# Per-layer-input squares summed on VectorE with one ones-product a group, and v's inverse-root seed in one instruction

## The edit

Two edits. First, a function `gathered(ph)` names the P phases whose squares are summed as in D1, D2 and O: layer 0's both, and layer 1's half 0. There `sy2` of block 0 is written by ScalarE into the bank itself (after waiting for the bank's last readers), seven `fo` steps on VectorE add the others, the last into the SQY buffer, and a single `SY` with start and stop multiplies that by the ones. A SQY buffer is released by its `fo` and no longer by its `SY`. The `LAST` phase keeps its eight products a group. The planner no longer advances TensorE's planned time for products in gathered phases.

Second, `vrs` makes its seed, magic - (bits >> 1), in one instruction that multiplies the bits by -0.5 and adds the magic number, in place of a shift and a multiply-add; `step_us` has 1.8 for 2.0 for it.

```diff
@@ embed
-            late.append(("SY", ph, g, m))
-            if len(late) > 2:
-                P.pe(late[-3], mm_us(GROUPS[s][late[-3][2]][1]))
-                if late[-3][3] == KC - 1:
-                    P.ready[ph, late[-3][2]] = P.clock + 0.2
-            if m == 0:
+            if gathered(ph):
+                if m:
+                    P.put("dve", te + 1.6, ("fo", ph, g, m))
+                if m == KC - 1:
+                    P.put("pe", te + 3.2, ("SY", ph, g, m))
+                    P.ready[ph, g] = te + 3.6
+                else:
+                    pass
+            else:
+                late.append(("SY", ph, g, m))
+                if len(late) > 2:
+                    P.pe(late[-3], mm_us(GROUPS[s][late[-3][2]][1]))
+                    if late[-3][3] == KC - 1:
+                        P.ready[ph, late[-3][2]] = P.clock + 0.2
+            if m == 0 and gathered(ph):
+                P.take(("sy2", ph, g, 0), SBANK[s][g], *[("t" if final else "h", ph, g, k) for k in range(KC)])
+            elif m == 0:
                 P.take(("SY", ph, g, 0), SBANK[s][g], *[("t" if final else "h", ph, g, k) for k in range(KC)])
@@
+def gathered(ph):
+
+    return ph[1] == "P" and (ph[0] < L - 1 or ph[2] == 0)
@@ step_us
-"vrs": 2.0
+"vrs": 1.8
@@ assign
             elif kind == "sy2":
-                in_turn("SQY", NSQY, st, ("SY",) + key)
+                if gathered(key[0]) and key[2] < KC - 1:
+                    if key[2]:
+                        in_turn("SQY", NSQY, st, ("fo",) + key)
+                else:
+                    in_turn("SQY", NSQY, st, ("SY",) + key)
@@ tensor_program
-                if m == 0:
-                    pe.wait_ge(*P.before[st])
-                pe.wait_ge(("sy2", ph, g, m))
-                mm(sbank(ph, g), ONESB[:], SQY[buf["sy2", ph, g, m]][:, 0:n], start=m == 0, stop=m == KC - 1).then_inc(inc, 1)
+                if gathered(ph):
+                    pe.wait_ge(("fo", ph, g, m))
+                else:
+                    if m == 0:
+                        pe.wait_ge(*P.before[st])
+                    pe.wait_ge(("sy2", ph, g, m))
+                mm(sbank(ph, g), ONESB[:], SQY[buf["sy2", ph, g, m]][:, 0:n], start=m == 0 or gathered(ph), stop=m == KC - 1).then_inc(inc, 1)
@@ scalar_program
-                act.wait_ge(*prior[st])
                 act.wait_ge(("y2", ph, g, m))
-                eng.activation(out=SQY[buf[st]][:, 0:n], in_=Y(ph, g, m), func=AF.Square).then_inc(inc, 1)
+                if m == 0 and gathered(ph):
+                    act.wait_ge(*P.before[st])
+                    eng.activation(out=sbank(ph, g), in_=Y(ph, g, m), func=AF.Square).then_inc(inc, 1)
+                else:
+                    act.wait_ge(*prior[st])
+                    eng.activation(out=SQY[buf[st]][:, 0:n], in_=Y(ph, g, m), func=AF.Square).then_inc(inc, 1)
@@ vector_program
-                q = SQY[buf["sq", ph, g, m]][:, 0:n]
+                sq = "sy2" if name == "P" else "sq"
+                q = SQY[buf[sq, ph, g, m]][:, 0:n]
...
-                own(ts(out=IT, in0=VE.bitcast(I32), scalar1=1, scalar2=None, op0=ALU.logical_shift_right))
-                own(ts(out=IT, in0=IT, scalar1=-1.0, scalar2=1597463007.0, op0=ALU.mult, op1=ALU.add))
+                own(ts(out=IT, in0=VE.bitcast(I32), scalar1=-0.5, scalar2=1597463007.0, op0=ALU.mult, op1=ALU.add))
```

More of the change, by code:

```diff
@@ L451, in embed @@
             P.put("pool" if sy_pool(ph, m) else "act", te + 1.0, ("sy2", ph, g, m))
-            late.append(("SY", ph, g, m))
-            if len(late) > 2:
-                P.pe(late[-3], mm_us(GROUPS[s][late[-3][2]][1]))
-                if late[-3][3] == KC - 1:
-                    P.ready[ph, late[-3][2]] = P.clock + 0.2
-            if m == 0:
+            if gathered(ph):
[15 more added lines that the diff above has]
+            elif m == 0:
                 P.take(("SY", ph, g, 0), SBANK[s][g], *[("t" if final else "h", ph, g, k) for k in range(KC)])
         for i in (2, 1):
-            P.put("pe", P.clock + 3.6 - 0.4 * i, late[-i])
+            if late:
+                P.put("pe", P.clock + 3.6 - 0.4 * i, late[-i])
         for st in late[-2:]:
@@ L707, in step_us @@
         return {"t": stt, "h": stt, "y2": stt, "xa": 0.155 + n / 600.0, "glu": stt + (0.8 if nsa else 0.0), "fax": tt + (0.3 if nsa else 0.0),
-                "cva": 2 * stt, "lnm": 2 * tt + 0.3, "sps": stt + (0.25 if nsa else 0.0), "vst": 1.75, "vrs": 2.0, "vap": 1.5, "vn": 3.2, "chs": 3.0,
+                "cva": 2 * stt, "lnm": 2 * tt + 0.3, "sps": stt + (0.25 if nsa else 0.0), "vst": 1.75, "vrs": 1.8, "vap": 1.5, "vn": 3.2, "chs": 3.0,
                 "wsm": 3.0, "pads": 0.6}.get(kind, tt)
@@ L1602, in vector_program @@
                 n = GROUPS[s][g][1]
-                q = SQY[buf["sq", ph, g, m]][:, 0:n]
+                sq = "sy2" if name == "P" else "sq"
+                q = SQY[buf[sq, ph, g, m]][:, 0:n]
                 a = sbank(ph, g)
-                dve.wait_ge(("sq", ph, g, m))
+                dve.wait_ge((sq, ph, g, m))
                 if m == 1:
-                    dve.wait_ge(("sq", ph, g, 0))
+                    dve.wait_ge((sq, ph, g, 0))
                 else:
```

## The program it belongs to

```python
x = x + 0.5 * rms_norm(swiglu(rms_norm(x, f1_pre), f1_wg, f1_wu, f1_wd), f1_post)
h = rms_norm(x, m_pre);  z = h @ w_in            # split into a, b and c parts
y_a = a_b * conv3(a_c * a_val)
u = gelu(b_u);  v = layer_norm(gelu(b_v), b_lng, b_lnb)      # 4 heads of 128, per token
y_b = u * (tril(b_ws) @ v + b_bias)                          # per chunk of 128 tokens
y_c = silu(layer_norm(dwconv31(c_val * sigmoid(c_gate)) + c_cb, c_lng, c_lnb))
x = x + rms_norm(concat(y_a, y_b, y_c) @ w_out, m_post)
x = x + 0.5 * rms_norm(swiglu(rms_norm(x, f2_pre), f2_wg, f2_wu, f2_wd), f2_post)
gate = sigmoid(rms_norm(x, e_pre) @ e_wg)
x = x + rms_norm(gate * (p @ e_wp), e_post)                  # per-layer input
```

## The kernel as it stood

| | us |
|---|---|
| median of 3 runs | 2586.94 |
| lowest of them | 2585.25 |
| the profiled execution | 2589.79 |
| its span on core 3, the slowest | 2588.0 |
| spans of the 8 cores | 2576.9 to 2588.0 |

### Its profile

The page is one execution under the profiler, slowest core; times in us unless marked ns, Lnnn a source line. Parts: engine busy times, 40 slices in busy tenths (PEclk is TensorE's granted clock), DMA queues, the critical chain, the costliest instruction groups (busy, mean ns, idle before and its releaser), DMA issues.

```text
span 2588.0 us, 45635 instructions; the slowest of 8 cores (2576.9 to 2588.0 us)
## 1 busy us (share of the span) xinstructions
PE 2497.6 (97%) x15396; PEld 1397.5 (54%) x15396; DVE 1135.6 (44%) x2386; ACT 1088.5 (42%) x1989; POOL 677.2 (26%) x877
## 2 busy tenths in 40 slices
PE   7999999989999999999999999999899999999995
PEld 4666444555456664445566554445554666544543
DVE  3421721278773216226532654116776621442456
ACT  5312611386762126135422543127586512431344
POOL 1000400265550004013300431005546300310232
PEclk9999999999999999999999999999999999999998
DMA  9543444425345434455445544443335544444632
GB/s 198 96 89 67 81 77 71 81 44 86 55 83 91 78 69 82 74 86 94 78 79 83 109 82 78 79 70 63 67 66 75 90 74 73 75 82 74 133 65 82
DMA packets 66657, 212.25 MB, mean 82 GB/s; under 512 B 9952, under 2 KB 14976, under 8 KB 66400
## 3 DMA queue, kind: packets, MB, share of 16 engines
q0 software_dynamic: 53136, 189.84, 43.7%
q1 hardware_dynamic: 13296, 19.50, 2.6%
HBM read 390.47 MB, written 9.63 MB: 155 GB/s over the span
## 4 chain that ended last, share of the span: by engine, by line
PE 87%; ACT 3%; DVE 3%; issue 3%; DMA 2%; POOL 1%; SPq 0%; DVEq 0%; ACTq 0%; POOLq 0%
PE PS L1191 46%; PE PS L1201 23%; PE PS L1342 4%; PE PS L1331 4%; PE PS L1242 3%; PE PS L1290 2%; PE PS L1264 2%; DMA XS<-xG 1%; ACT L1365 1%; PE PS L1282 1%; PE PS L1352 1%; DVE HS L1652 1%; DMA HID<-ROWS 0%; PE PS L1225 0%; POOL HID L1826 0%
## 5 line engine op out<-in xcount | busy, mean ns | idle before, releaser
L1191 PE MATMUL PS<-HS,RING 128*128 128x512 bf16 (+2 forms) x7040 | 1240.0, 338 | 9.9 <-ACT TM L1385 5.4
L1191 PEld LDWEIGHTS PS<-HS,RING 128*128 128x128 bf16 x7040 | 688.3, 98 | 554.0 <-issue 18.0
L1201 PE MATMUL PS<-HID,RING 128*128 128x512 bf16 (+2 forms) x3520 | 617.8, 338 | 0.0
L1850 POOL DMA_DIRECT2D RING<-W x356 | 193.9, 545 | 1494.2 <-PE PS L1191 908.9
L1599 DVE TENSOR_TENSOR HID<-TM,PS 128x512 bf16<-128x512 f32 (+2 forms) x440 | 256.3, 584 | 693.4 <-PE PS L1191 681.5
L1385 ACT ACTIVATE TM<-PS 128x512 f32<-128x512 f32 (+2 forms) x440 | 225.5, 515 | 747.6 <-PE PS L1191 745.9
L1201 PEld LDWEIGHTS PS<-HID,RING 128*128 128x128 bf16 x3520 | 344.4, 98 | 269.7
L1858 POOL TENSOR_TENSOR XS<-XS,TB 128x512 f32<-128x512 f32 (+2 forms) x300 | 309.1, 1045 | 260.3 <-DVE TB L1627 257.3
L1610 DVE TENSOR_TENSOR PS<-SQY,PS 128x512 f32<-128x512 bf16 (+2 forms) x180 | 106.4, 591 | 384.3 <-ACT SQY L1396 383.5
L1396 ACT ACTIVATE SQY<-PS 128x512 bf16<-128x512 f32 (+2 forms) x210 | 108.1, 516 | 393.6 <-PE PS L1201 370.2
L1652 DVE SCALAR_TENSOR_TENSOR HS<-XS,VECT,PS 128x512 bf16<-128x512 f32 (+2 forms) x320 | 188.2, 639 | 45.1 <-ACT PS L1418 44.8
(11 more groups left out here) (119 smaller groups left out, 1530.4 us busy)
## 6 DMA issues: line engine op xcount, KB each, us to landing
RING<-W POOLq DMA_DIRECT2D x356, 512.0 KB, 5.2
XS<-xG SPq DMA_DIRECT2D x12, 512.0 KB, 11.0
yG<-XS SPq DMA_DIRECT2D x16, 256.0 KB
yG<-XS SPq DMA_DIRECT2D x24, 128.0 KB
RING<-pG POOLq DMA_DIRECT2D x3, 520.0 KB, 5.9
XS<-xG SPq DMA_DIRECT2D x4, 272.0 KB, 8.3
yG<-XS SPq DMA_DIRECT2D x8, 136.0 KB
XS<-xG SPq DMA_DIRECT2D x4, 256.0 KB, 10.8
```

What stands on the lines that cost most here:

```text
L1191: ins = mm(pbank(st, 0, n), wtile(l, (name, j), s, (0 if kind == "Ug" else 1024) + k * 128), Hk(s, g, k), start=k == 0, stop=k == KC - 1)
L1201: ins = mm(pbank(st, 0, n), wtile(l, (name, u // 16), s, (u % 16) * 128), HJ(s, g, j), start=j == 0, stop=j == JC - 1)
L1850: eng.dma_start(out=dst[:, 0:SLOT], in_=Wd[l * NW + WPOS[key]]).then_inc(sem, 16)
```

## Measured

New time over old: 0.9976, so close to no change.

| | before | after |
|---|---|---|
| median of 20 runs | 2586.85 us | 2581.97 us |
| lowest | 2585.12 | 2576.29 |
| the profiled execution | 2589.79 | 2578.96 |
| mean of its eight core spans | 2582.1 | 2571.9 |

The ratio is 0.9976 [0.9968, 0.9984]: 6.2 us less on the slowest core, 4.9 by the medians. 2579.3 was predicted. On the mean over the eight cores the kernel won more, 10.2 us in the two profiled executions. That of after is a short one: over 15 runs of after the mean is 2573.0, and before has 2581.9, 2580.7 and 2581.6 over 16, 12 and 21 runs in three later series, so 8 to 9 us is nearer. (Executions in which a whole die ran at a lower clock are left out of all comparisons, so a ratio is not that of the medians.)

A forecast was written before the change was run, and what follows sets the result against it. TensorE, busy 97% of the span, was taken as the bound; 3.8 + 3.0 + 0.8 - 0.5 + 0.5 = 7.6 us saved takes the median from 2586.94 to 2579.3 us, range 2571 to 2590.

The forecast's parts named there:

- (a): Layer 0 first half, group 0, and layer 1 first half, groups 0 and 1: adds hidden, 3.8 us saved.
- (b): Layer 0 second half, two groups of 512 columns: 3.0 us saved, possible loss of 0 to 2 us taken as 0.
- (c): Layer 0 first half, groups 1 and 2: 0.8 us saved, between all 1.6 saved and one more stall.
- (d): Layer 1 first half, group 2, near the end: from 0.8 us saved to 3.0 lost, taken as 0.5 lost.
- The mixers: Both layers' mixers: a new planner order may move them either way by the two mixers' difference, 2.1 us.
- The seed: One `vrs` instruction less in 18 pairs of chunks, few of them gating: between 0 and 5.0 us, 0.5 saved.
- rival 3: Shorter seed lies on the path in most pairs, beside full product savings: 14.2 us, 2572.7 us; chance 0.10.
- Sum: Whole kernel: 3.8 + 3.0 + 0.8 - 0.5 + 0.5 = 7.6 us saved, median becoming 2579.3 us.
- rival 1: VectorE becomes the bound and the clock falls with it; three new stalls give 2589.7 us; chance 0.12.
- Rival 2: Saving given back in (c), (d) and the mixers, reordered by the planner's new costs: about 2587 us; chance 0.15.

The follow-up runs named there:

- put_back: The kernel after plus a needless ones-product ahead of the embedding's matmuls of each block but the first in gathered groups; 2584.28 us.
- g_only: The kernel before with the first edit alone, seed in two instructions, `vrs` planned at 2.0; median 2578.45 us, ratio 0.9962.
- seven: The kernel after, with layer 1's first-half group 2 keeping its eight products; ratio to before 0.9967.
- adds_twice: The kernel after plus one VectorE multiplication of the bank by 1.0 ahead of each add of P; 2598.87 us.
- plan_only: The kernel before with only the planner's cost of `vrs` changed from 2.0 to 1.8, every instruction kept; ratio 1.0016.
- clock_only: The kernel before with all its products, but TensorE's planned time not advanced for products of the phases the change gathers; ratio 0.9981.
- all_20: The kernel after with the planner's cost of `vrs` kept at 2.0; median 2572.38 us, ratio to before 0.9940.
- s_only: The kernel before with the second edit alone, seed in one instruction and `vrs` planned at 1.8; ratio 1.0015.
- seven_20: The kernel after with layer 1's first-half group 2 keeping its eight products and `vrs` planned at 2.0; median 2570.26 us, ratio 0.9932, repeated 0.9953.

## Looking back

### Why the prediction was right or wrong

**(a), right.** P 1/0 fell by 2.3 us, 7 x 0.215 + 7 x 0.12 to the digit, and put_back returns 2.2. Group 0 of layer 0's first half is counted under (c).

**(b), right.** P 0/1 fell by 2.2 us. Products trail their gates, so ten of the 14 lay between the first and the last gate (10 x 0.215 = 2.2); the other four came behind it, outside the cut. TensorE is never idle in the stretches that answer to 1431 to 1446 and 2392 to 2422 (columns as in the earlier trace rows):

```profile
1425.00:1440.00 15.00, 15.00 (x71) 6.76 (x69) 10.94 (x18) 13.07 (x22) 6.05 (x6) 1.00 0.36 66
2382.00:2408.00 26.00, 26.00 (x156) 15.11 (x155) 14.72 (x27) 13.31 (x27) 3.81 (x6) 1.00 0.45 79
```

**(c), undersized.** 0.8 us was taken, between bounds of 1.6 saved and a stall of 4; the saving came nearly in full. P 0/0 fell by 3.5 in the table, but it has two lengths: in before 40.3 us on three cores and 42.0 on five, in after 37.5 on six and 39.2 on two. The shorter ones have a granted clock of 1.00 there, the longer ones 0.96. From like to like it fell by 2.8, and 18 of the 21 products lay within the cut: 7 x 0.215 + 6 x 0.12 + 5 x 0.11 = 2.8. The other 0.6 is three cores more at the full clock, and not steady: g_only, with the same work, has the longer form on five cores. The stall of 1.99 us is on all eight cores of before, and before's core 1 runs the gates behind it in 1.09 us and not in the 2.02 of the earlier trace rows. So a stall need not cost the 2 us at the low clock that the prediction adds to it, and where it does they were 1.7 us. The rows of core 1:

```profile
1152.61 0.39 PE L1352 MATMUL PS<-RING 128*128 128x272 bf16 x2 [1.99 <-DVE SH L1784]
...
1154.05 1.09 PE L1342 MATMUL PS<-HS,RING 128*128 128x272 bf16 x8
```

One stall is left in after, in the place of the 1.99:

```profile
1159.93 0.61 PE L1376 MATMUL PS<-RING 128*128 128x272 bf16 x2 [2.21 <-DVE SH L1812]
```

**(d), the step that named the wrong cause.** The end grew by 2.4 us, within the bound of 3.0 that was put down to adds on a full VectorE. But seven, without those adds, has 69.7 there, and adds_twice, with twice as many, 71.1 against 70.4. plan_only and clock_only, with every product in place, have 69.6 and 68.7 against before's 68.0, so another order is enough. The length of this stretch goes with the granted clock. The eight cores of after run the same queues, and fall into two sets. Stretches of 11 us, from 10 us behind the first gate of the end (length, PE, PEld, DVE, ACT, POOL, clock, DMA, GB/s), of cores 3 and 5:

```profile
core 3: us, PE busy (x) PEld busy (x) DVE busy (x) ACT busy (x) POOL busy (x), PEclk, DMA share, GB/s
2495.00:2506.00 11.00, 9.55 (x46) 6.14 (x47) 9.69 (x19) 4.65 (x12) 3.10 (x3) 0.55 0.43 86
...
core 5: us, PE busy (x) PEld busy (x) DVE busy (x) ACT busy (x) POOL busy (x), PEclk, DMA share, GB/s
2492.00:2503.00 11.00, 9.64 (x58) 6.41 (x57) 9.70 (x20) 5.40 (x15) 3.10 (x3) 0.71 0.40 79
```

Cores 1, 3 and 7 show 0.55 to 0.57 and take 72.3 to 72.6 us for the end, the other five show 0.68 to 0.71 and take 69.1 to 69.3. TensorE's waits there stand in the same places on cores 3 and 5, the two largest are the same to 0.01 us (2.72 or 2.73 and 2.62), and the third is 1.68 on core 3 and 1.86 on core 5, so the longer stretch does not have the longer waits. Over the whole end, first to last gate, on cores 3 and 5:

```profile
2485.30:2557.90 72.60, 58.65 (x349) 36.88 (x348) 53.10 (x99) 45.73 (x87) 23.10 (x26) 0.86 0.29 75
...
2482.10:2551.20 69.10, 54.99 (x350) 35.08 (x349) 52.85 (x99) 45.72 (x87) 23.08 (x26) 0.90 0.29 79
```

TensorE is busy 3.7 us longer with the same matmuls, and length times clock is 62.4 and 62.2 us: the clock accounts for the whole difference. In the same 11 us seven of before's eight cores show 0.79 to 0.85. Over the whole end five of them have 0.95 and take 67.0 or 67.1, two have 0.92 and take 69.3; core 3 has 0.93 and takes 70.2. In g_only all eight show 0.58 to 0.63 in the 11 us and take 71.5 to 71.9; in all_20, of the same order, seven show 0.66 to 0.72 and take 69.1 to 69.5. adds_twice has 71.1 against after's 70.4: four of its cores are in the long set, not three (0.4 us), and those of the short set take 69.7 to 69.9, so a second set of adds costs some 0.5 us, and after's own adds none that shows: its short set lies under seven's 69.4 to 69.8 (one core 70.7). That the 2.4 us from before to after are the clock is read from these sets; no run holds the clock fixed. The 11 us lie behind TensorE's waits for tanh (after, core 3):

```profile
2491.12 1.87 PE L1366 MATMUL PS<-HS,RING 128*128 128x256 bf16 x8 [1.33 <-ACT TM L1538]
2495.09 1.86 PE L1366 MATMUL PS<-HS,RING 128*128 128x256 bf16 x8 [1.68 <-ACT TM L1538]
```

Gates of 256 columns take 1.87 us at 1.2 GHz where the earlier trace rows has 1.22 and before's block ahead of it 1.03. This also bears on the slowest core: core 3 is among the three that paid. Over 15 runs of after the slowest core lies 5.9 us above the mean of the cores; in before it is 4.1, 4.0 and 5.4 in the three series. So part of what the mean won probably did not reach the metric, which these figures suggest and do not settle.

**The mixers, the step that missed.** The prediction took the difference of the two mixers in one trace, 2.1 us, as the measure of what another order may do. It was +3.7 and -7.2. Two mixers of one plan say nothing of the orders that other plans give. The two were also not one event: the first comes from a number in `step_us`, the second from a clock that no longer advances, and each can be had alone. The sum also had no term for the mixers' clock: slower matmuls are 2.3 us of the loss in one and 2.2 of the gain in the other.

**The seed, right at 0.5 us for this kernel.** s_only against plan_only shows 0.6. In the order planned with 2.0 the shorter seed went with 4.9 us, close to the 5.0 of rival 3, but not by that rival's path: the mixers, where it would sit, hold 1.3 to 2.1 of it, and the end with its clock, where no seed runs, holds 2.0 to 2.3. Nothing on record ties the 4.9 to the 5.0.

**Sum and rivals.** The sum said 7.6 us, the slowest core shows 6.2 by the ratio, the mean of the profiled executions 10.2; the range held it. It came near partly by luck: the mixers were 3.0 better than the 0.5 forecast, as the sum of a loss and a gain that it had not foreseen, and the end 1.9 worse. Of rival 1, only its clock part was seen, in a mixer and at the end, and not for the adds. Rival 2 had the right mechanism, mixers reordered by the planner, and the wrong sign for their sum.

**Left open.** Why layer 0's order with 1.8 has the longer waits step by step, what decides the clock that a core gets at the end, where another with the same queues gets a different one, and how 18 short instructions bear on it; the traces show that they go together, not the way from the one to the other. after and all_20 were not timed in one series.

### What to carry to other kernels

Where a list schedule sets the queues, run the planner's side of an edit by itself, with the instructions unchanged: here one number cost 4 us and one line on the planned clock gave 5, beside some 7 from the products within the P stretches. A matmul taken out where TensorE never waits is worth its start-to-start spacing, not its duration, and an engine at half its span may still have room for only one more instruction a block in the stretch that counts. When a stretch differs on cores that run the same queues, read the granted clock of each before looking for a wait.

### What was unexpected of the hardware

The length of the end follows the granted clock over it, on all eight cores of all 14 profiled executions. It takes 67.0 or 67.1 us at a mean clock of 0.95 to 0.97, 69.1 to 70.7 at 0.90, 71.3 to 71.6 at 0.88 and 71.8 to 73.0 at 0.86 or 0.87; between 0.91 and 0.93 it takes 68.4 to 70.3. Cores of one execution with the same queues differ so by 3.3 us in after, and by 4.8 in the repeat of seven_20. In layer 0's P the same wait of 1.99 us is followed by the lower clock on five cores of before and not on the other three. Gates of 256 columns run in 1.03 us at the upper of the two clock levels (2.4 GHz) and in 1.87 behind the waits, near the lower one (1.2).
